# Moving the residual sums of the output stage to GpSimd, and the gate's bias of tiles 14 and 15 to VectorE

### What is the reference?

```python
def rms_norm(x, g):
    xf = x.astype(jnp.float32)
    var = jnp.mean(xf * xf, axis=-1, keepdims=True)
    return (xf * lax.rsqrt(var + EPS) * g.astype(jnp.float32)).astype(x.dtype)

def mixer_layer(x, p_l, ...):
    ...
    merged = g_a * (y_sg @ Wa) + g_b * (y_lru @ Wb)
    x = x + rms_norm(merged @ w_out, norm_post)                    # residual sum
    x = x + jax.nn.sigmoid(x @ w_ple_gate + b_ple_gate) * (p_l @ w_ple)
    return x, new_conv, new_h, z
```

### What does the change do?

GpSimd does the residual sum of each tile right after the `rstd` of that tile, and VectorE's `residual` goes. Whatever waited for VectorE's sum (the cast, the loads of old x, now also the last operation of `out_gate`) waits for GpSimd's. `NB` rises from 14 to 16, so that VectorE adds the gate's bias of tiles 14 and 15 as well; their extra matmuls and the separate banks of tile 15 go. Tile 16 stays as it was.

```diff
-NB = 14
+NB = 16
...
-        def bank_g(t): return 0 if t == 15 else 4
...
# gate(t) on TensorE
                 elif t <= NB:
                     te.wait_ge(dve_gb, t)
-                elif t == 15:
+                if t == NT - 1:
                     te.wait_ge(dve_x1s, 16)
-                else:
-                    te.wait_ge(act_tgt, 16)
...
# ScalarE
-                act(... in_=x1(t)[0:n, :], func=AF.Copy)._wait_ge(dve_x1, t + 1).then_inc(act_x1b, 1)
+                act(... in_=x1(t)[0:n, :], func=AF.Copy)._wait_ge(pool_x1, t + 1).then_inc(act_x1b, 1)
...
# VectorE
-            def residual(t):
-                n = rows(t)
-                ve.wait_ge(d_xo[t % 4], 16 * (t // 4 + 1))
-                tt(out=x1(t)[0:n, :], in0=x1(t)[0:n, :], in1=xo(t)[0:n, :], op=ALU.add)._wait_ge(dve_x1s, t + 1).then_inc(dve_x1, 1)
...
+                if part == 0:
+                    ve.wait_ge(pool_x1, t + 1)
                 stt(out=yv(t)[0:n, cs], in0=tgt(t)[0:n, cs], scalar=0.5, in1=x1(t)[0:n, cs], op0=ALU.mult,
...
             ms_o(0)
             out_norm(0)
             ms_o(1)
-            residual(0)
             out_norm(1)
-            residual(1)
             for t in range(NT):
                 if t + 2 < NT:
                     ms_o(t + 2)
                     out_norm(t + 2)
                 if t < NB:
                     gate_bias(t)
-                if t + 2 < NT:
-                    residual(t + 2)
                 out_gate(t, 0)
                 out_gate(t, 1)
...
# GpSimd
             for t in range(NT):
-                rstd(pool_rso, t + 1, dve_mso, so(t) + 1, so(t) + 2, 1, rows(t))
+                n = rows(t)
+                rstd(pool_rso, t + 1, dve_mso, so(t) + 1, so(t) + 2, 1, n)
+
+                ge.wait_ge(d_xo[t % 4], 16 * (t // 4 + 1))
+                ge.wait_ge(dve_x1s, t + 1)
+                ge.tensor_tensor(out=x1(t)[0:n, :], in0=x1(t)[0:n, :], in1=xo(t)[0:n, :], op=ALU.add).then_inc(pool_x1, 1)
...
# SyncE, loads of the old x
-                    sp.wait_ge(dve_x1, t - 3)
+                    sp.wait_ge(pool_x1, t - 3)
```

More of the change, by code:

```diff
@@ L284, in build_nc @@
         dve_x1s = sem("dve_x1s")
-        dve_x1 = sem("dve_x1")
+        pool_x1 = sem("pool_x1")
         dve_gb = sem("dve_gb")
@@ L612, in gate @@
                     te.wait_ge(dve_gb, t)
-                elif t == 15:
+                if t == NT - 1:
                     te.wait_ge(dve_x1s, 16)
-                else:
-                    te.wait_ge(act_tgt, 16)
                 te.wait_ge(d_x1T[t % 3], 16 * (t // 3 + 1))
-                for b, c0, w in ((4, 0, 512), (5, 512, 256), (0, 768, 256)) if t == NT - 1 else ((bank_g(t), 0, 512), (bank_g(t) + 1, 512, 512)):
+                for b, c0, w in ((4, 0, 512), (5, 512, 256), (0, 768, 256)) if t == NT - 1 else ((4, 0, 512), (5, 512, 512)):
                     if t == 0:
@@ L839, in cast_x1 @@
                     se.wait_ge(d_x1T[t % 3], 16 * (t // 3))
-                act(out=x1b(t)[0:n, :], in_=x1(t)[0:n, :], func=AF.Copy)._wait_ge(dve_x1, t + 1).then_inc(act_x1b, 1)
+                act(out=x1b(t)[0:n, :], in_=x1(t)[0:n, :], func=AF.Copy)._wait_ge(pool_x1, t + 1).then_inc(act_x1b, 1)
             def tanh_g(t):
                 n = rows(t)
[L844 to L849, removed]
+                act(out=tgt(t)[0:n, :], in_=tgt(t)[0:n, :], func=AF.Tanh, scale=0.5)._wait_ge(dve_gb, t + 1).then_inc(act_tgt, 1)
             square_o(0)
```

### What does the profiler show before the change?

The page is one execution under the profiler, slowest core; times in us unless marked ns, Lnnn a source line. Parts: engine busy times, 40 slices in busy tenths (PEclk is TensorE's granted clock), DMA queues, the critical chain, the costliest instruction groups (busy, mean ns, idle before and its releaser), DMA issues.

```text
span 713.3 us, 10239 instructions; the slowest of 8 cores (709.6 to 713.3 us)
## 1 busy us (share of the span) xinstructions
PE 697.2 (98%) x3843; PEld 331.0 (46%) x3843; DVE 468.9 (66%) x614; ACT 342.8 (48%) x525; POOL 101.5 (14%) x165
## 2 busy tenths in 40 slices
PE   8799999999999999999999999999999999999996
PEld 3345444444454444444444444444444444444443
DVE  4789574789898989889983321412313257887886
ACT  4786444866868586686863112021021133443342
POOL 2578331010101001010111001000100010000000
PEclk9999999999999999999999999999999999999999
DMA  8965053230303033030346411311131585556534
GB/s 169 263 211 89 1 89 58 47 59 2 61 1 59 5 56 50 11 60 1 59 65 148 73 30 30 60 30 30 30 60 30 115 178 154 175 152 186 177 105 126
DMA packets 38506, 58.91 MB, mean 83 GB/s; under 512 B 20085, under 2 KB 20533, under 8 KB 38074
## 3 DMA queue, kind: packets, MB, share of 16 engines
q0 software_dynamic: 12240, 25.20, 22.4%
q1 hardware_dynamic: 26064, 32.99, 15.5%
q10 hardware_dynamic: 154, 0.07, 0.1%
HBM read 69.40 MB, written 9.72 MB: 111 GB/s over the span
## 4 chain that ended last, share of the span: by engine, by line
PE 89%; DVE 3%; DMA 3%; POOL 2%; issue 1%; ACT 0%; POOLq 0%; DVEq 0%; SPq 0%; ACTq 0%
PE psA L443 62%; PE psA L602 8%; PE psA L625 7%; PE psA L430 5%; PE psA L451 2%; PE psA L472 2%; PE psA L642 2%; DMA ring<-wst 1%; POOL smalls L1189 1%; DVE zy L917 1%; DMA ylru<-xin 1%; PE psA L462 1%; DMA zy<-zy 1%; PE psA L418 1%; DVE ylru L1138 0%
## 5 line engine op out<-in xcount | busy, mean ns | idle before, releaser
L443 PE MATMUL psA<-hT,ring 128*128 128x512 bf16 x1536 | 338.3, 379 | 0.7 <-DVE zy L917 0.5
L443 PEld LDWEIGHTS psA<-hT,ring 128*128 128x128 bf16 x1536 | 148.4, 98 | 175.6 <-issue 1.6
L1185 POOL DMA_DIRECT2D ring<-wst x80 | 43.3, 550 | 394.4 <-PE psA L482 213.5
L1063 DVE SCALAR_TENSOR_TENSOR S<-S,psA 128x1024 f32<-128x1024 f32 x16 | 19.4, 1220 | 110.1 <-PE psA L443 110.1
L1189 POOL TENSOR_TENSOR smalls<-smalls,nhalf 128x2 f32<-128x2 f32 (+2 forms) x68 | 52.6, 778 | 166.8 <-DVE smalls L1107 127.3
L978 DVE SCALAR_TENSOR_TENSOR mg<-mg,pv 128x1024 f32<-128x1024 f32 x48 | 61.6, 1283 | 21.1 <-ACT mg L717 20.0
L794 ACT ACTIVATE S<-psA,hb 128x1024 f32<-128x1024 f32 x16 | 17.9, 1116 | 118.3 <-PE psA L443 116.9
L625 PE MATMUL psA<-hT,zy 128*128 128x512 bf16 (+2 forms) x280 | 62.1, 373 | 0.0
L430 PE MATMUL psA<-ring,hT 128*128 128x512 bf16 (+1 forms) x272 | 61.5, 379 | 0.0
L602 PE MATMUL psA<-ring,mg 128*128 128x512 bf16 (+1 forms) x272 | 61.3, 379 | 0.1
L443 PE MATMUL psA<-zy,ring 128*128 128x512 bf16 x256 | 56.6, 379 | 0.0
(11 more groups left out here) (136 smaller groups left out, 813.4 us busy)
## 6 DMA issues: line engine op xcount, KB each, us to landing
ring<-wst POOLq DMA_DIRECT2D x80, 256.0 KB, 5.8
hT<-xin SPq DMA_DIRECT2D x16, 512.0 KB, 4.5
yout<-ylru SPq DMA_DIRECT2D x16, 512.0 KB, 3.2
ylru<-xin SPq DMA_DIRECT2D x10, 512.0 KB, 10.7
mg<-xin SPq DMA_DIRECT2D x6, 512.0 KB, 12.1
hT<-wpg POOLq DMA_DIRECT2D x2, 1024.0 KB, 17.2
S<-pin POOLq DMA_DIRECT2D x1, 1056.0 KB, 11.4
wab<-wabx POOLq DMA_DIRECT2D x1, 512.0 KB, 5.3
```

Source lines behind the costliest of these rows:

```text
L443: m = mm(psA[:, BANKS[key][h], :], lhsT=ring[:, i % NRING, k, :], rhs=src[:, k, c0:c0 + 512], start=(k == 0), stop=(k == KC - 1))
L1063: stt(out=ta(v), in0=ta(v), scalar=1.0, in1=pair(("bA", v)), op0=ALU.add, op1=ALU.mult)._wait_ge(pe_bA, v + 1).then_inc(dve_t1, 1)
L1185: ge.dma_start(out=ring[:, i % NRING].rearrange("p k n -> p (k n)"), in_=wst[i]).then_inc(d_o if i >= O0 else d_r[i % NRING], 16)
```

### What were the times without the change?

| | before |
|---|---|
| median of 3 runs | 715.96 us |
| the profiled execution | 714.66 us, span of its slowest core 713.3 us |
| spans of the 8 cores | 709.6 to 713.3 us |
| granted TensorE clock of the cores | 0.997 to 1.0 |
| busy: PE / DVE / ACT / POOL | 697.2 / 468.9 / 342.8 / 101.5 us |
| output stage, 620 to 680 us: PE busy | all of it |
| the same 60 us: DVE / ACT / POOL busy | 49.56 / 24.86 / 3.83 us |
| last 13.3 us: PE / DVE / ACT / POOL busy | 8.19 / 7.97 / 3.33 / 0.00 us |

### What was expected?

The prediction took TensorE's 7.77 us per tile to bound the steady stage and tile 16's sum, cast and transposing DMA to bound the end. A GpSimd sum ending about 1.2 us later gave 717.2 us, range 715.4 to 719.5.

### Faster or slower?

About level: a run takes 0.36% more time than it did.

The changed kernel takes 718.38 us (median of 7 runs) where the kernel before takes 715.6 us on the same chip: 1.0036 times as long, 95% interval 1.0024 to 1.0049.

The account below looks back on a forecast made before the run.

Parts of the forecast that it names:

- likeliest case: Whole kernel: time within 0.3% of the kernel before, chance 0.72; slower had 0.22, faster 0.06.
- The step that failed: Output tail: tile 14's bias, behind tile 16's normalization, delays tile 15's gate some 1.7 us, fitting before transposed tile 16.
- the path through the transposed tile: Last tile: residual sum of tile 16, cast, 4.19 us transposing DMA, then gate of tile 16; sets the end.
- bring nothing: Tail on TensorE: four dropped bias matmuls, 0.38 us or less, lie before the same wait and gain nothing.
- GpSimd's sum: Tile 16's residual sum: estimated 2.5 us, bounded 1.23 to 3.7, against VectorE's 1.23; end about 1.2 us later.
- The steady tiles: Steady output stage: TensorE paces at 7.77 us per tile; the sum leaves VectorE's waiting time, so no gain.
- The feared exclusion: Steady stage: GpSimd's sum holds each gate bias about 2 us; VectorE's round reaches 9.7 us, end near 744 us.

### Why was the prediction right in range and wrong in its likeliest case?

The time was forecast as 717.2 us, 715.4 to 719.5, most likely within 0.3% of before. It is 718.38 us, 0.36% slower: inside the range and on the forecast side, but more than twice the forecast loss.

**Main cause, shown.** VectorE now adds the bias of tile 14, and the gate of tile 15 writes the banks which that bias reads. The bias stands behind the normalization of tile 16 in VectorE's list, so TensorE idles 2.63 us ahead of that gate, and on six of eight cores of the profiled execution the granted clock then halves: the gate takes up to 5.3 us in place of 3.45. Filling the gap with ten matmuls whose result nobody reads, and nothing else, took the ratio to before from 1.0036 to 1.0010 and every core's tail (from the start of VectorE's bias of tile 13 to the end) to 22.4 us, where cores with the slow clock had 24.0. Giving tile 15 its own banks again did the same (1.0011). The bias part alone, with the sums left on VectorE, already costs 1.0025.

**The step that failed.** The prediction said that the bias of tile 14 "delays the gate of tile 15 by some 1.7 us, but that fits ahead of the transposed tile 16". The delay was right: the gate starts 8.6 us after the bias of tile 13 begins, before it was 6.8. That it fits holds only nearly, and only at the full clock: counted from the bias of tile 13, the gate of tile 16 starts after 13.9 us on a core that keeps the clock, and after 13.7 where tile 15 has its own banks and the transposed tile sets that start. A delay of TensorE was counted as time only, though it is idle time too. On the slowest core the clock answered it with another 1.9 us, the gate of tile 16 started after 15.6 us, and the path through the transposed tile was no longer the last.

**What was left out.** The bias matmuls that go were said to "bring nothing". The two of tile 14 take 0.43 us off TensorE's work right ahead of the gap, and so widen it. And the bias of tiles 14 and 15 was counted as matmuls that go, not as VectorE work that comes: VectorE's 1.22 us now stands between the gate and the tanh, where before the tanh read PSUM directly. With the clock held, the tails of all cores are alike at 22.2 to 22.4 us. With the gap filled the last path is VectorE's and ScalarE's bias, tanh and half-width operations of tiles 14 to 16; with own banks for tile 15 it is GpSimd's sum and the DMA of tile 16, and the two end within 0.1 us of each other. The kernel before had 20.4 to 22.8 us there, 21.1 in the mean; its three longest tails are the cores on which TensorE waited for the transposed tile 16. So about half of the growth of the mean tail, 1.2 of 2.5 us, is not the clock's. What that adds to the time of the slowest core is not resolved: the two kernels that hold the clock are at 1.0010 and 1.0011, with intervals that hold 1.

**GpSimd's sum.** Estimated at 2.5 us, it takes 2.36 us. The Trainium skill's page "GPSIMD Engine Reference", section "Elementwise — side-by-side cycle accounting", gives 4.5 us for twice the length; half of that, an estimate, is 2.25 us, and the trace is 5% above it. The forecast was that the end comes about 1.2 us later, through sum, cast and DMA. With only the sums moved, the slowest core's last chain is that path, and the kernel took 716.83 us against 715.21, 1.0020 (1.0005 to 1.0035), part of it again by a slow clock on three cores. In the whole change this path is hidden: TensorE is still busy with the delayed gate and the `ple` products when the transposed tile 16 arrives. By the chains, then, the two losses do not add up; the times alone could not tell, as 1.0025 and 1.0020 would add up to 1.0045, within the interval of the whole change.

**The steady tiles** gain nothing, as forecast: the pace is TensorE's 7.77 us before and after, and VectorE's freed 1.2 us per tile turn into idle time ahead of `out_gate` (1.19 us behind the tanh).

**The feared exclusion** of the two engines, by which a GpSimd sum would hold up each gate bias by about 2 us and the kernel would end near 744 us (fourteen times its 1.9 us, on top of 716, is nearer to 743), did not reach the bias, which ran for its whole 1.23 us beside GpSimd's sum. But there is such an exclusion for other operations. With only the sums moved, VectorE's half-width operation with two SBUF inputs took 2.41 us beside the sum of tile 16, and 0.69 us elsewhere; in the changed kernel it keeps its 0.69 us. The Trainium skill's page "SBUF — State Buffer", section "Who interferes with whom", says that a VectorE instruction with at most one SBUF input, outside the two-port modes, does not contend with GpSimd, and that one with two SBUF inputs does where GpSimd reads SBUF. Both agree with the traces: the bias reads PSUM and one SBUF tile; the half-width operation and VectorE's old sum read two, and GpSimd's power, which took 1.42 us beside an old sum, takes 0.54 to 0.57 us everywhere else, before and after.

### What carries over to other kernels?

Where TensorE sets the pace, taking work off another engine buys nothing in the steady state; read the change at the ends instead, and follow every new wait to the engine that then stands idle. Idle time of TensorE near the end should be priced twice, as delay and as a possible half clock for the work behind it. When an engine takes over the reading of a PSUM bank, look at what stands ahead of that read in its list: a second pair of banks can keep the next product out of that wait.

### What did the runs show of the hardware?

- Equal idle times of TensorE did not give equal clocks. After 2.63 us of idle the clock halved on six of eight cores in the profiled execution of the changed kernel, and on two of eight with the bias part alone. With the sum part alone, ahead of the gate of tile 16, it halved after 2.42, 2.46 and 2.67 us, but not after 2.54, 2.20 and three times 1.14 to 1.17 us. In the kernel before it held after 2.27 us. What decides between them was not tried.
- On the slowest core the half clock cost the gate of tile 15 1.86 us (5.31 against 3.45), and some 1.7 us of the tail. The Trainium skill's page "TensorE: Matmul & The Clock Gate", section "Part 1: The HAM clock gate", says that the clock has a full and a half level that follow recent activity; slices of this trace that lie at one level show 1.00 or 0.50.
- GpSimd's sum takes the same time for 64 rows as for 128 (2.35 and 2.36 us).
- Beside a GpSimd sum of 2.35 us, a VectorE operation that reads PSUM and one SBUF tile kept its 1.23 us, and one that reads two SBUF tiles took 2.41 us in place of 0.69.
